# Mixer weights split in four parts, loads queued by the release of their place, norm tables after the first product group

### What does this kernel compute?

```python
def trunk_layer(x, cond, P, l, ctx):
    mod = (jax.nn.silu(cond) @ P['w_mod'][l] + P['b_mod'][l])[:, None, :]
    sh1, sc1, g1, sh2, sc2, g2 = jnp.split(mod, 6, axis=-1)
    h = rmsnorm(x, P['norm1_g'][l]) * (1 + sc1) + sh1
    aq, ak, av, bu, bv, cq, ck, cv, gl = jnp.split(h @ P['w_in'][l], SPLIT_IDX, axis=-1)
    ...
    gates = jax.nn.sigmoid(gl.astype(jnp.float32)).astype(x.dtype).reshape(b, s, N_BRANCH, D_MODEL)
    merged = (gates[:, :, 0] * (oa.reshape(b, s, A_Q) @ P['w_a_o'][l])
              + gates[:, :, 1] * (ob @ P['w_b_o'][l])
              + gates[:, :, 2] * (oc.reshape(b, s, C_Q) @ P['w_c_o'][l]))
    x = x + g1 * (merged @ P['w_out'][l])
    h2 = rmsnorm(x, P['norm2_g'][l]) * (1 + sc2) + sh2
    x = x + g2 * expert_choice_moe(h2, P['w_router'][l], P['b_router'][l], P['w_gate'][l], P['w_up'][l], P['w_down'][l])
    return x, new
```

### Which lines change?

The split of a unit is cut in four steps of two k-blocks each, placed one by one behind different tiles of the group before; the products of a unit's first tile wait for each pair of k-blocks by itself. In the second layer's head three modulation steps stand ahead of the first `sq` instead of eight. `tab` moves from ahead of the first `ht` to behind the first product group. The loads are queued by the product that frees their place (`released`), the gain of the gated branch has a semaphore of its own, and in the second layer the first four loads (two `w`, two `mp`) stand ahead of the wait for the expert results instead of the first two. At the start, the first five modulation loads stand ahead of the bias columns.

```diff
+    def part(wu, *parts):
+        return [("w", wu, i) for i in parts] if wu < WU else []
+
     s = []
     if l:
-        s += [("w", 0), ("w", 1)]
+        s += part(0, 0, 1, 2, 3) + part(1, 0, 1, 2, 3)
     s += [("x", 0), ("x", 1), ("x", 2)]
...
-        s += [("ms", l, MC - 1), ("w", 0), ("w", 1)]
+        s += [("ms", l, MC - 1)] + part(0, 0, 1, 2, 3)
     else:
-        for i in range(8):
+        for i in range(3):
             s += mod()
         s += [("sq", 0), ("sq", 1)]
-    s += [("tab",), ("ht", 0)]
+    s.append(("ht", 0))
     for t in range(NT):
...
         s.append(("q", 0, t))
+        if l == 0 and t:
+            s += part(1, t - 1)
+    s.append(("tab",))
     for t in range(NT):
         s.append(("q", 1, t))
-        if t == 0:
-            s.append(("w", 2))
         s.append(("ns", 1, t))
         if t in (1, 3):
             s += mod()
+        if t:
+            s += part(2, t - 1)
...
             for i in range(4):
-                k = [("g", v, i // 2, i % 2)] + mod() + [("p", v, i // 2, i % 2)]
-                if i == 0:
-                    if QU + v + 1 < WU:
-                        k.append(("w", QU + v + 1))
-                    if v + 1 < GV:
-                        k.append(("wo", v + 1))
+                k = [("g", v, i // 2, i % 2)] + mod()
+                if i >= 2:
+                    k += part(QU + v + 1, 2 * i - 3)
+                k.append(("p", v, i // 2, i % 2))
+                if i in (1, 2):
+                    k += part(QU + v + 1, 2 * i - 2)
+                if i == 2 and v + 1 < GV:
+                    k.append(("wo", v + 1))
...
             s.append(("o", w, t))
-            if t == 0:
-                s.append(("w", QU + GV + w + 1))
-            if w == 0 and t == 2:
-                s.append(("w", WU - 1))
+            if t:
+                s += part(QU + GV + w + 1, t - 1)
+            if w == 0 and t:
+                s += part(WU - 1, t - 1)
...
-LOADS = [[k for k in ALL if k[0] == l and k[1] in ("mp", "w", "wo")] for l in range(DEPTH)]
...
+def w_part(k):
+    return k[1] == "w" and k[3] == 0
+
+
+def released(k):
+
+    l, kind = k[:2]
+
+    first = FG[0, "mp", 0, MC - 1 - EARLY] if l == 0 else -1
+    if kind == "w":
+        b = w_before(l, k[2])
+        return first if b is None or l and k[2] < 2 else b
+    if kind == "mp":
+        if early(k):
+            return FG[0, "mp", 0, k[3] - EARLY] if k[3] >= EARLY else -1
+        return FG[MSLOT[MSN[k] - 1]] if MSN[k] else first
+    if kind == "wo":
+
+        return FG[l, "p", k[2] - 2, 1, 1] if k[2] >= 2 else FG[l, "mp", l, MC + 1] if l else first
+    return FG[l, "q", 0, NT - 1]
+
+
+
+LOADS = [sorted([k for k in ALL if k[0] == l and (k[1] in ("mp", "wo") or w_part(k))] + [(l, "vgain")], key=released)
+         for l in range(DEPTH)]
...
-                ahead = 2 if l else 0
+                ahead = 4 if l else 0
...
-                        if t == 0:
-                            pe.wait_ge(w_low, W_NO(l, u) + 1)
...
                         for k in range(KB):
+                            if t == 0 and k % 2 == 0:
+                                pe.wait_ge(w_low, WN[l, "w", u, k // 2] + 1)
...
-                        w_filled(act, l, wu)
-                        w_free(act, l, wu)
-                        copy(WH[s][:, :, :], WR[s][:, :, :]).then_inc(w_high, 1)
+                        if i == 0:
+                            w_filled(act, l, wu)
+                            w_free(act, l, wu)
+                        c = slice(2 * i, 2 * i + 2)
+                        copy(WH[s][:, c], WR[s][:, c]).then_inc(w_high, 1)
...
-                        TT(WL[s][:, :, :], WR[s][:, :, :], WH[s][:, :, :].bitcast(f32), ALU.subtract
-                           ).then_inc(w_low, 1)
+                        TT(WL[s][:, c], WR[s][:, c], WH[s][:, c].bitcast(f32), ALU.subtract).then_inc(w_low, 1)
```

More of the change, by code:

```diff
@@ L159, in steps @@
             s.append(("q", u, t))
-            if t == 0:
-                s.append(("w", u + 1))
             if t < 4:
                 s += mod()
+            if t:
+                s += part(u + 1, t - 1)
             if u == 2:
@@ L172, in steps @@
         s.append(("q", 4, t))
-        if t == 0:
-            s.append(("w", 5))
         if t == 1:
@@ L178, in steps @@
             s += mod()
+        if t:
+            s += part(5, t - 1)
         if t >= 2:
@@ L186, in steps @@
             k = [("q", u, t)]
[L187 to L190, removed]
             if t < 4:
                 k += mod()
+            if t:
+                k += part(u + 1, t - 1)
+            if t == 2 and u == 6:
+                k.append(("wo", 0))
             if sv:
@@ L516, in build @@
         par_in = sem("par_in")
-        PARS = 11
+        vg_in = sem("vg_in")
+        PARS = 10
         const_ready = sem("const_ready")
@@ L616, in w_free @@
                 eng.wait_ge(fg_done, b + 1)
-        def W_NO(l, wu):
-            return WN[l, "w", wu]
         def raw_of(n):
@@ L670, in load @@
                                      ).then_inc(w_in[w_slot(l, wu)], 16)
+                    elif k[1] == "vgain":
+                        sp.wait_ge(hq_done, l * 4 * NT + 2 * NT)
+                        sp.dma_start(VGAIN[:, :], A["b_v_norm"][l:l + 1].to_broadcast([128, 256])).then_inc(vg_in, 16)
                     else:
@@ L688, in _ @@
                     sp.wait_ge(added, ADDED[l])
[L689 to L692, removed]
                 if l == 0:
@@ L696, in _ @@
                     ahead = EARLY
+                    for d in range(DEPTH):
+                        sp.dma_start(bcol[:, d], A["b_col"][d]).then_inc(col_in, 16)
+                        sp.dma_start(ncol[:, d], A["n_col"][d]).then_inc(col_in, 16)
                 par(ROPE[:, :, :, :], A["rope"])
@@ L708, in _ @@
                     load(k)
-                    if k[1] == "w" and k[2] == 2:
-                        sp.wait_ge(hq_done, l * 4 * NT + 2 * NT)
-                        par(VGAIN[:, :], A["b_v_norm"][l:l + 1].to_broadcast([128, 256]))
                 for m in range(E * FFC):
@@ L928, in _ @@
                         _, v, s, h = tok
-                        if s == 0 and h == 0:
-                            pe.wait_ge(w_low, W_NO(l, QU + v) + 1)
                         bank = bank_of(key)
@@ L933, in _ @@
                         for k in range(KB):
+                            if s == 0 and h == 0 and k % 2 == 0:
+                                pe.wait_ge(w_low, WN[l, "w", QU + v, k // 2] + 1)
                             for i, (a, b) in enumerate(((WH, HTH), (WL, HTH), (WH, HTL))):
@@ L961, in _ @@
                         wu = QU + GV + w0
-                        if t == 0:
-                            pe.wait_ge(w_low, W_NO(l, wu) + 1)
                         bank = bank_of(key)
@@ L967, in _ @@
                         for k in range(KB):
+                            if t == 0 and k % 2 == 0:
+                                pe.wait_ge(w_low, WN[l, "w", wu, k // 2] + 1)
                             for i, (a, b) in enumerate(((MTH, WH), (MTH, WL), (MTL, WH))):
@@ L972, in _ @@
                     elif kind == "ws":
-                        pe.wait_ge(par_in, 16 * (l * PARS + PARS - 1))
+                        pe.wait_ge(par_in, 16 * (l * PARS + PARS))
                         t_bank(key)
@@ L1216, in _ @@
                     elif kind == "w":
-                        wu = tok[1]
+                        _, wu, i = tok
                         s = w_slot(l, wu)
-                        w_filled(act, l, wu)
-                        w_free(act, l, wu)
-                        copy(WH[s][:, :, :], WR[s][:, :, :]).then_inc(w_high, 1)
+                        if i == 0:
[3 more added lines that the diff above has]
+                        copy(WH[s][:, c], WR[s][:, c]).then_inc(w_high, 1)
                     elif kind == "wo":
@@ L1475, in _ @@
                     elif kind == "tab":
-                        dve.wait_ge(par_in, 16 * (l * PARS + PARS - 1))
+                        dve.wait_ge(par_in, 16 * (l * PARS + PARS))
                         link(TS(sink8[:, :], sink[:, :], 1.0 / SCALE, None, ALU.mult))
@@ L1551, in _ @@
                                                 axis=AX.X, op=ALU.add).then_inc(st4_ready, 1)
-                        dve.wait_ge(par_in, 16 * (l * PARS + PARS))
+                        dve.wait_ge(vg_in, 16 * (l + 1))
                         v = YB[:, :, 256:512]
```

### What does the profiler show before the change?

One profiled execution on the slowest core, in us unless ns is written; L12 is line 12 of the kernel. 1 busy time (PEld: TensorE's weight loads), 2 busy tenths in 40 slices (PEclk: granted clock), 3 DMA queues, 4 the chain that ended last, 5 costly groups with the idle time before them and its releaser, 6 DMA issues.

```text
span 2686.8 us, 33332 instructions
## 1 busy us (share of the span) xinstructions
PE 2378.2 (89%) x13977; PEld 1890.7 (70%) x13977; DVE 1607.8 (60%) x1792; ACT 1250.9 (47%) x1284; POOL 344.6 (13%) x197
## 2 busy tenths in 40 slices
PE   5888889989959999999938788899899699999997
PEld 4767778889946666666617677888899466666664
DVE  3433423324559999999725335233345699999995
ACT  3233223322237777777613323233231477777774
POOL 0000000000021222222110000000000222222221
PEclk9989998989969999999959889889899699999999
DMA  5322222121379999999632311111233799999993
GB/s 212 128 95 86 84 93 106 38 84 62 140 291 374 385 389 386 389 387 387 234 115 99 127 71 44 42 44 44 78 113 141 293 373 387 389 390 390 389 386 130
DMA packets 67542, 563.89 MB, mean 210 GB/s; under 512 B 13392, under 2 KB 15296, under 8 KB 30784
## 3 DMA queue, kind: packets, MB, share of 16 engines
q1 hardware_dynamic: 51488, 512.05, 49.1%
q0 software_dynamic: 14464, 44.46, 5.7%
q10 hardware_dynamic: 1440, 5.24, 0.5%
HBM read 540.09 MB, written 21.63 MB: 209 GB/s over the span
## 4 chain that ended last, share of the span: by engine, by line
PE 78%; DVE 8%; DMA 6%; ACT 3%; issue 3%; SPq 1%; POOL 0%; DVEq 0%; ACTq 0%; POOLq 0%
PE ps L1168 39%; PE ps L935 13%; PE ps L924 7%; PE ps L953 4%; PE ps L969 3%; DMA MW<-in_w_mod 3%; PE ps L1091 3%; PE ps L894 2%; DMA WR<-in_w_in_out 2%; PE ps L1141 1%; PE ps L867 1%; DVE WL L1467 1%; ACT WH L1180 1%; SPq L682 1%; PE ps L1068 1%
## 5 line engine op out<-in xcount | busy, mean ns | idle before, releaser
L1744 DVE TENSOR_TENSOR w_lo<-ER,w_hi 128x2048 fp32r<-128x2048 f32 x378 | 857.2, 2288 | 112.1 <-ACT w_hi L1180 111.5
L1180 ACT ACTIVATE w_hi<-ER 128x2048 fp32r<-128x2048 f32 x384 | 736.0, 1918 | 204.0 <-PE ps L1168 197.7
L1168 PE MATMUL ps<-w_hi,xT 128*80 128x512 f32 x2048 | 568.8, 395 | 2.1 <-DVE xT L1752 2.1
L1168 PEld LDWEIGHTS ps<-w_hi,xT 128*80 128x80 f32 x2048 | 301.9, 149 | 164.6 <-DVE xT L1752 2.6
L1168 PE MATMUL ps<-w_lo,xT 128*80 128x512 f32 x1024 | 319.1, 393 | 0.0
L1168 PE MATMUL ps<-w_hi,hT 128*80 128x512 f32 x1024 | 290.8, 397 | 2.3 <-DVE hT L1752 2.3
L935 PE MATMUL ps<-HTH,WH 128*128 128x320 f32 x768 | 254.5, 331 | 2.9 <-ACT GS L1343 2.9
L935 PE MATMUL ps<-HTH,WL 128*128 128x320 f32 x768 | 249.3, 325 | 0.0
L935 PE MATMUL ps<-HTL,WH 128*128 128x320 f32 x768 | 248.6, 324 | 0.0
L1168 PEld LDWEIGHTS ps<-w_lo,xT 128*80 128x80 f32 x1024 | 152.2, 149 | 85.4 <-issue 1.6
L1168 PEld LDWEIGHTS ps<-w_hi,hT 128*80 128x80 f32 x1024 | 150.6, 150 | 82.2 <-DVE hT L1752 2.7
(11 more groups left out here) (258 smaller groups left out, 3716.9 us busy)
## 6 DMA issues: line engine op xcount, KB each, us to landing
ER<-in_w_gate SPq DMA_DIRECT2D x64, 2048.0 KB, 11.7
ER<-in_w_up SPq DMA_DIRECT2D x64, 2048.0 KB, 11.5
ER<-in_w_down SPq DMA_DIRECT2D x64, 2048.0 KB, 9.9
WR<-in_w_in_out SPq DMA_DIRECT2D x46, 1024.0 KB, 4.9
MW<-in_w_mod SPq DMA_DIRECT2D x40, 1024.0 KB, 4.9
MWE<-in_w_mod SPq DMA_DIRECT2D x8, 1024.0 KB, 9.3
x_norm<-XM POOLq DMA_DIRECT2D x10, 512.0 KB, 3.0
M<-g_rows POOLq DMA_DIRECT2D x8, 512.0 KB, 8.4
```

The costliest lines, as they stand in the source:

```text
L1168: last = nc.tensor.matmul(ps[0:CT, bank + h], lhs[:, a, 2 * q + k], w[:, n % UB, k, 512 * h:512 * h + 512], start=q == 0 and k == 0 and i ...
L1180: copy = lambda out, src, **kw: nc.scalar.activation(out, src, ACT.Copy, **kw)
L1744: TT(w_lo[:, n % UB], raw_of(n)[2], w_hi[:, n % UB].bitcast(f32), ALU.subtract).then_inc(lo_ready, 1)
```

### What were the times without the change?

| | |
|---|---|
| time, median of 3 | 2693.68 us |
| time of the profiled execution | 2688.64 us |
| its span | 2686.8 us |
| TensorE busy | 2378.2 us (89%) |
| VectorE busy | 1607.8 us (60%) |
| ScalarE busy | 1250.9 us (47%) |
| chain that ended last, by engine | PE 78%, DVE 8%, DMA 6%, ACT 3%, issue 3% |
| mean granted TensorE clock | 0.93 |

### What was predicted before the run?

The prediction took TensorE, broken by waits in the mixers, as the chain that bounds the kernel. Its terms, 41 + 36 + 16 + 10 - 9 = 94 us saved, gave 2600 us, range 2565 to 2640 us.

### Faster or slower?

The edit saved 4.2% of the run time.

The kernel after takes 2580.65 us (median of four runs, 2578.16 to 2585.05) beside 2694.51 us of the kernel before in the same comparison: ratio 0.958, 95% interval 0.9562 to 0.9599. That is 113.9 us less. The profiled execution has a span of 2576.3 us, 110.5 us less than before.

The account below looks back on a forecast made before the run.

Parts of the forecast that it names:

- The heads: Start of both layers: earlier first mean square, tables off the path; second layer 31 + 4 us, first 6 us, together 41 us.
- The queue and its clock: Mixers: loads queued by release go out one product earlier, 28 us, and about 8 us for TensorE's slower clock after gaps.
- products moved to later slots: Second layer's head: two modulation products move to later slots, counted as 4 us against the gain.
- The modulation loads: Mixers: 34 us of TensorE waits behind a blocked weight unit; 28 us saved, about 8 more by the clock, 36 us.
- The splits: Mixers: parts a tile later save about 8 us per layer, 16 us; smaller splits spread between tiles 10 us more.
- 10 us of smoothing: Mixers: the smaller splits spread between tiles should give 10 us more.
- The fixed costs of the cut: Weight splits: each now pays four fixed costs, mostly off the path, counted as 5 us against the gain.
- The way to slower: Attention: parts late in VectorE's order, TensorE waits 3 us at each of 44 units; about 2720 us; slower given 0.03.
- The clock: Mixers: TensorE's slower clock after gaps from late modulation loads would cost less, about 8 us saved.

### Why was the prediction right, and which of its terms were wrong?

The kernel became 113.9 us faster (2694.51 to 2580.65 us); the forecast was 2600 us, 94 us faster, with a range of 2565 to 2640 us. The main cause of the gain is the new treatment of the weight splits, the steps in which ScalarE and VectorE turn a loaded unit into its high and low half. They are cut in four, start one tile later and are spread over the tiles. With queue and heads as in the kernel after, but the splits whole and directly behind the first tile of a group, the kernel took 2637.97 us, so cutting and moving them is worth 57.3 us, half of the gain, where the forecast had 21 us. The heads are worth 39.4 us (2677.35 us with the new queue alone, 2637.97 us with the heads added), and the new queue 16 us where it stands alone (2677.35 against 2693.38 us) and nothing on top of the rest (2579.92 us with the old queue put back). The sum 16.0 + 39.4 + 57.3 us is 112.7 us. These shares hold for this order of adding the changes: as the old queue is as good once the splits have moved, the queue's 16 us would go to the splits in another order.

That the total came so near is in part luck. The queue and its clock brought 20 us less than booked and the splits 36 us more, and the two misses offset each other.

**The heads, forecast at 41 us less 4 us for products moved to later slots: held, at 39.4 us.** The forecast put the second layer's first mean square 17 us behind the last expert product; it came 16.6 us behind it (1298.9 to 1315.46 us), where it had been 48.3 us. With eight modulation steps there again, instead of three, that head was 19.3 us longer and the kernel took 2598.30 us, 17.7 us more, since each product needs a load of its own through one place. The other 15.8 us of that head's 35.1 are left for the tables, 4.2 us in the timeline of before, and the loads that now stand ahead of the expert results; these were not run apart.

**The modulation loads, forecast at 36 us: the step that failed.** The prediction said that TensorE's 34 us of waits for these loads outside the second head would turn into about 28 us of time, and 8 us more by the clock. With the new queue alone the waits fell as said, from 69.0 to 35.5 us, but the kernel gained only 16 us. In the product groups TensorE's idle time fell by 7.8 us in place of 28, since 18.9 us of waits for the emptying of a bank came in. There the load of the next unit (5.31 us), its copy on ScalarE (1.92 us) and its subtraction on VectorE (2.29 us) stood in both engines' order ahead of that emptying. The late modulation load had covered this wait. In addition the prediction tied the gain to the queue, while the new places of the splits bring the loads into a good order under the old rule too: with the old queue the time was 2579.92 us. A wait that TensorE shows tells who came last, not what the time would be without it.

**The splits, forecast at 16 + 10 - 5 = 21 us: far too small, at 57.3 us.** The prediction named the right mechanism, engines that stand on a unit's load and its split before they empty a bank, but looked for it in the wrong places. It took 8 us a layer from two load waits of 10.19 and 5.12 us on the chain. TensorE had work for most of the first and stood only 2.3 us at it (0.6 us in the second layer), and the output products, where the second stood, became 3.6 us shorter in both layers together. The gain lies in the product groups (20.5 us) and the gates (26.6 us), for which the prediction had 10 us of smoothing. The runs divide it: cutting each unit in four at the old place gives 17.7 us (2620.25 us), moving the four together one tile later 31.3 us (2588.92 us), spreading them over the tiles 8.3 us (2580.65 us), the last with uncertain size. In the product groups the later place takes three unit loads a layer, of 4.7 to 5.6 us each, off the chain of waits. In the gates, where the load had mostly landed, the whole split and the small one behind it put 4.8 us of ScalarE and VectorE between two things that TensorE needed; cut in four at the same place it was 3.0 us, and in the kernel after nothing stands there. The small split and the second unit's split moved too, and their share of the 31.3 us was not run apart.

**The fixed costs of the cut, forecast at 5 us mostly off the path: no harm seen.** VectorE's subtractions were busy for 124.8 us as 184 parts of 686 ns, against 105.2 us as 46 of 2288 ns. The Trainium skill, page "VectorE: DVE Perf Modes", section on the TRN2 errata, gives the time of an fp32 tensor_tensor add as (N + 151) cycles at 0.96 GHz, an estimate of 2291 and 691 ns; the trace of this subtraction agrees with 2288 and 686 ns. VectorE is 63% busy, and the cut in four at the old place gained 17.7 us in spite of them.

**The way to slower, TensorE waiting for the last part of each unit: did not come.** No wait for `WL` of any size is in TensorE's list after. Its price was also added up wrongly: 3 us at each of 44 units are 132 us, which on top of the forecast gives 2732 us and not 2720 us.

**The clock, forecast at 8 us: larger.** In the product groups the granted clock, a mean over stretches at 2.4 and at 1.2 GHz, rose from 0.91 and 0.89 to 0.94 and 0.93, and the same matmuls took 14.4 us less. The new queue alone already had 11.0 us of this and the heads added 4.4; the splits added nothing (344.5 us busy with whole units, 345.5 us after). It lies inside the terms above, not beside them.

### What carries over to other kernels?

On an engine that works its list in order, put a step that waits for a load where the load has landed, and not directly ahead of the emptying of a bank or of a maximum that TensorE needs; moving it by one tile gave more here (31.3 us) than cutting or spreading it. Do not judge it by how long VectorE stands: that rose to 187.3 us in the fastest kernel. When one wait is taken away, look in the trace for the wait that it covered, with its own price, before the gain is booked. And before a load queue is sorted anew, see whether a step moved in the common list does the same: here the new queue, worth 16 us alone, was worth nothing once the splits had moved.

### What did the runs show of the hardware?

In the kernel after the bias columns are asked for behind five loads of 1 MB in place of ahead of them. The chain of waits at the start of it:

```profile
5.71 15.64 DMA ncol<-in_n_col
```

Four loads of 4 and 8 KB, asked for from 4.11 to 5.71 us behind 5 MB, landed 15.6 to 16.4 us after they were asked for, and VectorE stood 3.47 us for them. In the kernel before, where the same four were asked for ahead of the large loads, they landed after 1.6 to 1.7 us. The first head still became 8.3 us shorter; what it would be with the columns first was not run.
